# A hybrid decoder step on eight cores: the prompt memory's own keys and values as rounded three-pass units

**Profiler page.** The page is one execution under the profiler, slowest core; times in us unless marked ns, Lnnn a source line. Parts: engine busy times, 40 slices in busy tenths (PEclk is TensorE's granted clock), DMA queues, the critical chain, the costliest instruction groups (busy, mean ns, idle before and its releaser), DMA issues.

```text
span 1104.8 us, 11796 instructions; the slowest of 8 cores (1075.5 to 1104.8 us)
## 1 busy us (share of the span) xinstructions
PE 996.4 (90%) x4360; PEld 616.4 (56%) x4360; DVE 822.4 (74%) x844; ACT 613.0 (55%) x697; POOL 449.1 (41%) x213
## 2 busy tenths in 40 slices
PE   5999999878888788999989998899999999999996
PEld 3779877534544344545665554455554545555553
DVE  6974277797857969978346789678796868987666
ACT  6551410534425457657326775667574757776673
POOL 4352320337540663333003354535444535544342
PEclk9985899979988898999989999999999999999999
DMA  9513221734578776988509999999998979999993
GB/s 294 186 59 102 105 100 39 283 139 176 179 237 281 270 267 216 351 298 280 186 26 342 337 346 335 331 318 328 338 331 300 339 286 336 330 344 341 335 371 131
DMA packets 41921, 281.59 MB, mean 255 GB/s; under 512 B 5177, under 2 KB 6233, under 8 KB 9463
## 3 DMA queue, kind: packets, MB, share of 16 engines
q1 hardware_dynamic: 38904, 265.13, 69.5%
q0 software_dynamic: 2288, 12.25, 3.3%
q10 hardware_dynamic: 672, 3.46, 0.9%
HBM read 279.00 MB, written 1.82 MB: 254 GB/s over the span
## 4 chain that ended last, share of the span: by engine, by line
PE 42%; DVE 16%; issue 4%; POOL 4%; DMA 3%; ACT 3%; ACTq 0%; DVEq 0%; POOLq 0%
PE ps L958 41%; DVE ring_l L1700 11%; DMA ring<-in_w 3%; POOL ring_l L673 3%; ACT hi_tail L710 2%; PE ps L1224 1%; DVE mem_t L1381 1%; DVE ta_l L1381 1%; DVE h L1381 1%; DVE tg L1381 0%; POOL gwx L648 0%; DVE h L1390 0%; DVE m_ssd L1381 0%; DVE mix_h L1393 0%; ACT nat L710 0%
## 5 line engine op out<-in xcount | busy, mean ns | idle before, releaser
L710 ACT ACTIVATE hi_tail<-ring 128x1024 fp32r<-128x1024 f32 x416 | 435.8, 1061 | 212.0 <-PE ps L958 183.3
L1700 DVE TENSOR_TENSOR ring_l<-ring,hi_tail 128x1024 fp32r<-128x1024 f32 x308 | 476.4, 1591 | 93.6 <-ACT hi_tail L710 91.9
L673 POOL TENSOR_TENSOR ring_l<-ring,hi_tail 128x1024 fp32r<-128x1024 f32 x108 | 312.7, 2899 | 399.6 <-ACT hi_tail L710 399.6
L958 PE MATMUL ps<-hi_tail,ta_h 128*65 128x512 f32 x320 | 130.0, 406 | 14.2 <-POOL ring_l L673 8.5
L958 PE MATMUL ps<-hi_tail,ta_l 128*65 128x512 f32 x320 | 128.0, 400 | 0.0
L958 PE MATMUL ps<-ring_l,ta_h 128*65 128x512 f32 x320 | 127.7, 399 | 0.0
L958 PE MATMUL ps<-hi_tail,hid_h 128*65 128x512 f32 x256 | 101.3, 396 | 6.8 <-POOL ring_l L673 3.6
L710 ACT ACTIVATE hi_in<-ring 128x1024 fp32r<-128x1024 f32 (+1 forms) x38 | 36.9, 971 | 118.6 <-PE ps L958 110.8
L958 PE MATMUL ps<-hi_tail,hid_l 128*65 128x512 f32 x256 | 100.7, 393 | 0.0
L958 PE MATMUL ps<-ring_l,hid_h 128*65 128x512 f32 x256 | 100.6, 393 | 0.0
L600 POOL TENSOR_TENSOR ring_l<-ring,hi_in 128x1024 fp32r<-128x1024 f32 (+1 forms) x24 | 57.4, 2392 | 99.3 <-ACT hi_in L710 99.3
(11 more groups left out here) (346 smaller groups left out, 1543.2 us busy)
## 6 DMA issues: line engine op xcount, KB each, us to landing
ring<-in_w SPq DMA_DIRECT2D x235, 1024.0 KB, 8.5
ring<-in_w_mem SPq DMA_DIRECT2D x4, 1024.0 KB, 8.8
xp_t<-in_xp_t SPq DMA_DIRECT2D x8, 460.0 KB, 9.8
ring<-in_w_bc SPq DMA_DIRECT2D x4, 528.0 KB, 3.5
xn<-in_mem_n ACTq DMA_DIRECT2D x2, 1024.0 KB, 6.2
mem_t<-in_mem_t POOLq DMA_DIRECT2D x1, 2048.0 KB, 8.9
ring<-in_cache_kt SPq DMA_DIRECT2D x2, 1024.0 KB, 8.8
ring<-in_mem_n SPq DMA_DIRECT2D x2, 1024.0 KB, 7.5
```

Source lines behind the costliest of these rows:

```text
L673: pool.tensor_tensor(ring_l[sl][:, w], ring[sl][:, w], hi_tail[i % HB_TAIL][:].bitcast(F32), ALU.subtract).then_inc(s.lo_p, 1)
L710: act.activation(out, in_, func, **kw).then_inc(sm, 1)
L958: return pe.matmul(bank_ap, lhsT, rhs, start=start, stop=stop, skip_group_check=share)
L1700: v.tensor_tensor(ring_l[sl][:, w], ring[sl][:, w], hi_tail[i % HB_TAIL][:].bitcast(F32), ALU.subtract).then_inc(s.lo_v, 1)
```

**Starting point.**

- time, median of 2 runs: 1109.92 us (1109.45 to 1110.38)
- profiled execution, its own time: 1106.7 us
- its span on the slowest core (core 5): 1104.8 us
- spans of the eight cores: 1075.5 to 1104.8 us
- mean granted clock of the cores: 0.942 (core 5) to 0.975 (core 2) of full speed
- PE busy on core 5: 996.4 us (90%)
- DVE busy: 822.4 us (74%)
- ACT busy: 613.0 us (55%)
- POOL busy: 449.1 us (41%)
- read from HBM: 279.00 MB, 254 GB/s over the span

**Computes.**

```python
def memory_kv(mem, p):
    b, m, _ = mem.shape                      # (1, 256, 2048)
    mn = rmsnorm(mem, p['norm_mem_g'])
    k = (mn @ p['w_k']).reshape(b, m, XA_HEADS, XA_HEAD_DIM)
    v = (mn @ p['w_v']).reshape(b, m, XA_HEADS, XA_HEAD_DIM)
    return k, v
...
    h = h + mix.astype(h.dtype) @ p['w_out']
    q = (rmsnorm(h, p['norm_xa_g']) @ p['w_q']).reshape(b, t, XA_HEADS, XA_HEAD_DIM)
    s = jnp.einsum('bthd,bmhd->bhtm', q.astype(f32), mem_k.astype(f32)) * (XA_HEAD_DIM ** -0.5)
    prob = jax.nn.softmax(s, axis=-1)
    o = jnp.einsum('bhtm,bmhd->bthd', prob, mem_v.astype(f32)).reshape(b, t, D_MODEL)
    h = h + o.astype(h.dtype) @ p['w_o']
    xm = rmsnorm(h, p['norm_mlp_g'])
    h = h + jnp.square(jax.nn.relu(xm @ p['w_up'])) @ p['w_down']
```

**Patch.** The four units of the memory's own keys and values join the units that are split. ScalarE rounds their halves too, VectorE or GpSimd forms the rest, and `keys_values` calls `three` for each tile. The stationary operand is split as well, once, in four pieces during the projection `w_o`: ScalarE writes the rounded `mem_h`, VectorE writes `mem_l` over `mem_t`. The transfers are the same in size, number and order.

```diff
--- before.py
+++ after.py
@@ -93,8 +93,8 @@
 
 
 
-OTHERS = {U_CK: "cache_kt", U_CK + 1: "cache_kt", U_MN: "mem_n", U_MN + 1: "mem_n", u_cv(0): "cache_v", u_cv(1): "cache_v",
-          **{u_kv(q): "w_mem" for q in range(KG)}}
+OTHERS = {U_CK: "cache_kt", U_CK + 1: "cache_kt", U_MN: "mem_n", U_MN + 1: "mem_n", u_cv(0): "cache_v", u_cv(1): "cache_v"}
+W_MEM = [u_kv(q) for q in range(KG)]
 
 ROUNDED = [n for n in range(U_OUT, N_UNIT) if n not in OTHERS]
 SLOTS_IN, SLOTS = 4, 8
@@ -221,6 +221,7 @@
         xo_l = at("xo_l", [P, KT, OB], A_XO, F32R)
         A_MT = take(16384)
         mem_t = at("mem_t", [P, KT, NMEM], A_MT)
+        mem_l = at("mem_l", [P, KT, NMEM], A_MT, F32R)
         wx = at("wx", [P, 4, 768], A_MT)
         A_PO = take(IN_W * 4)
         po = at("po", [96, IN_W], A_PO)
@@ -302,6 +303,8 @@
         rm_row = at("rm_row", [P, NMEM], A_RT + 2048)
         p_t = at("p_t", [P, 2, NMEM], A_RT + 3072)
         ps_z = at("ps_z", [P, 2, XAH, R], A_RT + 5120)
+
+        mem_h = [at("mem_h%d" % i, [P, KT // 2, NMEM], x, F32R) for i, x in enumerate((A_RT, A_E + 8192))]
 
         A_GLU = take(8192)
         kvo = at("kvo", [P, 2, GW], A_GLU)
@@ -478,6 +481,8 @@
         s.ss_rdy = sem("ss_rdy")
         s.psz_ev = sem("psz_ev")
         s.relu_rdy = sem("relu_rdy")
+        s.mh_rdy = sem("mh_rdy")
+        s.ml_rdy = sem("ml_rdy")
         s.y_rdy = sem("y_rdy")
 
         s.po_out = sem("po_out")
@@ -558,7 +563,7 @@
                 elif TURN[n]:
                     last = max(i for i in range(n) if SLOT[i] == SLOT[n])
                     sp.wait_ge(s.used, 2 * (last + 1))
-                name = OTHERS.get(n, "w_bc" if 4 <= n < 8 else "w")
+                name = OTHERS.get(n, "w_bc" if 4 <= n < 8 else "w_mem" if n in W_MEM else "w")
                 i = seen[name] = seen.get(name, -1) + 1
                 width = 4 * BC if name == "w_bc" else 2048
                 sp.dma_start(slot(n)[:, 0:width], io[name][i]).then_inc(slot_in[SLOT[n]], 16)
@@ -896,6 +901,11 @@
             def rows_norm(L):
 
                 for n in range(4):
+                    if L == 1:
+                        hi_to(tail_end(U_O + 4 * n) + 5)
+                        act.wait_ge(s.used, 2 * U_O)
+                        k = 4 * (n % 2)
+                        go(mem_h[n // 2][:, k:k + 4, :], mem_t[:, 4 * n:4 * n + 4, :], ACT.Copy, s.mh_rdy)
                     hi_to(tail_end(RES_END[L] + RES_STEP[L] * n) + (7 if L and n < 3 else 3))
                     act.wait_ge(s.h_add, 4 * L + n + 1)
                     if L == 0 and n == 0:
@@ -1346,14 +1356,17 @@
             def keys_values(q):
 
                 u = u_kv(q)
-                pe.wait_ge(*arrived(u))
-                for k in range(4):
-                    for m in range(2):
-                        i = mm(ps[:, KV_BANK[m], :], mem_t[:, 4 * q + k, P * m:P * m + P], slot(u)[:, 512 * k:512 * k + 512],
-                               q == 0 and k == 0, q == KG - 1 and k == 3)
-                    if k % 2 == 1:
-                        i.then_inc(s.used, 1)
-
+                pe.wait_ge(s.ml_rdy, 4)
+                for hh in range(2):
+                    g = tail_end(u) - 1 + hh
+                    pe.wait_ge(*low_done(g))
+                    for k in (2 * hh, 2 * hh + 1):
+                        kk, w = 4 * q + k, slice(512 * (k % 2), 512 * (k % 2) + 512)
+                        for m in range(2):
+                            c = slice(P * m, P * m + P)
+                            i = three(ps[:, KV_BANK[m], :], mem_h[kk // 8][:, kk % 8, c], mem_l[:, kk, c],
+                                      hi_tail[g % HB_TAIL][:, w], ring_l[SLOT[u]][:, 512 * k:512 * k + 512], kk == 0, kk == KT - 1)
+                    i.then_inc(s.used, 1)
 
             for n in range(16):
                 m = 24 + n
@@ -1842,6 +1855,10 @@
                     nat_turned(19 + n, tb_h[:, 4 * n - 4:4 * n, :], tb_l[:, 4 * n - 4:4 * n, :])
             nat_turned(23, tb_h[:, 12:16, :], tb_l[:, 12:16, :])
             for n in range(4):
+                lo_to(tail_end(U_O + 4 * n) + 3)
+                v.wait_ge(s.mh_rdy, n + 1)
+                k, w = 4 * (n % 2), slice(4 * n, 4 * n + 4)
+                tt(mem_l[:, w, :], mem_t[:, w, :], mem_h[n // 2][:, k:k + 4, :].bitcast(F32), ALU.subtract, s.ml_rdy)
                 h_add(1, n)
                 if n:
                     h_turned(1, n - 1, 4)
@@ -1877,7 +1894,7 @@
 
 
 _IN = {
-    "w": (N_UNIT - 4 - len(OTHERS), P, 2048), "w_bc": (4, P, 4 * BC), "w_mem": (4, P, 2048), "gains": (P, 5, KT), "consts": (P, N_CST),
+    "w": (N_UNIT - 4 - len(OTHERS) - len(W_MEM), P, 2048), "w_bc": (4, P, 4 * BC), "w_mem": (4, P, 2048), "gains": (P, 5, KT), "consts": (P, N_CST),
     "xp_t": (P, KT, NT * WO), "xo_t": (P, KT, OB), "h": (OB, D), "mem_t": (P, KT, NMEM),
     "mem_n": (2, P, D), "s5_lam": (P, 3, NST), "s5_bp": (2, P, NST, 32), "s5_c": (2, P, NST, 32),
     "s5_bt": (2, P, NST, P), "rows_small": (ROWS_SMALL,), "rows5": (3, GW), "conv_rows": (5, 768), "sc_rows": (3, GW),
```

**After the run.** New time over old: 1.0149, so slower.

With the change the kernel takes 1130.68 us (median of 11 runs), before 1109.92 us (median of 10). These medians also hold runs in which the cores of one die were slowed at a lower clock; among the undisturbed ones the ratio is 1.0149, 95% interval 1.0098 to 1.0200: about 1.5% slower, some 16 us. The forecast was 1108 us, between 1098 and 1118.

The account below looks back on a forecast made before the run. In MLP up TensorE was taken to set the pace mostly, with VectorE's and GpSimd's low parts close behind. 1109.9 us less 5.5 gained, plus 2 for waits and 1.5 for the split, gave about 1108 us, between 1098 and 1118.

Parts of the forecast that it names:

- Most of the split's 6.4 us of VectorE should hide in `w_o`: In the projection before MLP up: four new VectorE pieces of 1.6 us each mostly hide, adding 1.5 us.
- TensorE gains about 1.4 us per unit: In MLP up: 24 three-pass matmuls take about 5.5 us against about 6.9 us plain; 5.5 us gained over four units.
- The plain unit is a breather: In MLP up: idle time of about 6 us per unit holds most new low parts; remaining waits cost 2 us.
- the sum: Whole kernel: 1109.9 us, less 5.5 gained, plus 2 for waits and 1.5 for the split, about 1108 us.
- It ends on the other side: Rival in MLP up: VectorE and GpSimd set the pace, low parts and splits become waits; about 1118 us, no separate chance.

**Why the prediction was wrong.**

The main cause: the split of the memory's rows was put where VectorE had to stand still for it. A kernel with this split, but with the memory's own keys and values still computed in plain float32 units, took 1.08% longer than before (interval 0.74 to 1.42%); the whole change costs 1.49%. The stage of the projection `w_o` grew from 51.4 to 65.7 us. With VectorE's four pieces moved five halves later, and nothing else changed, it was 54.7 us. The second cause lies in MLP up: the inserted units shifted which halves GpSimd gets, and the stretch from the first to the last of these units took 177.4 us, with GpSimd's turns held as before 168.5 us. With both edits the kernel took as long as before (ratio 1.0005, interval 0.9961 to 1.0049). The change stayed within 2%, as predicted, but on the slower side and outside the range.

- **Most of the split's 6.4 us of VectorE should hide in `w_o`; 1.5 us were counted.** This step failed. The stage grew by 14.3 us. There are two errors in it. The first is the slack: one window of 10 us in which VectorE was busy for 6.91 us was taken for the stage, but that window (710 to 720 us) lay behind it, in MLP up, and over `w_o` VectorE was busy for 45.59 of 52 us on core 0 with the transfers at full share. The second, and the larger, is that the split was priced as busy time alone. The order of the program matters more: VectorE waits for a piece of ScalarE's that stands behind a high half, and that half waits for a buffer that TensorE has yet to free. TensorE has at most five halves of lead, 1.4 us each. From the free buffer to the next low part there are 1.06 us for the high half, 0.96 for `mem_h`, 1.24 for `mem_l` and 3.29 for the low part itself, 6.6 us, while three halves in hand last about 4.2 us. The difference, 2.4 us, is the first wait of TensorE (2.6 us measured). At the other three, where one more low part, VectorE's addition to `h` and ScalarE's squares of `h` also stand ahead of the piece, it waited 3.4 to 3.6 us. On every core that is about 12.9 us of waits where there were 3.8 us before, and the lower clock behind them is the rest. Placed well, the same pieces cost 3.3 us in `w_o` and 1.3 us behind it, so the hidden share was sized too high even there.
- **TensorE gains about 1.4 us per unit.** Right in the main. A keys-and-values unit and the four units behind it took 18.03 us before and 16.73 us after where TensorE did not wait, 1.3 us less, 5.2 us over four. On precision the Trainium skill ("FP8 and Floating Point Precision", section "TensorE Precision Notes") says that true float32 takes four passes of the array. The trace agrees: a plain product of 512 columns took 0.86 us here (8 products, with two records each, in about 6.9 us), a rounded pass 0.23 us.
- **The plain unit is a breather that can hold most of the new low parts; 2 us were taken off the gain.** This step failed too, and not by the breather. With the change the stretch from the first to the last of these units grew by 5.5 us, where the sum had 3.5 us less. With GpSimd's turns held where they were, and both new halves of each unit on VectorE, it took 168.5 us, and 168.0 us with the later pieces as well: 3.4 and 3.9 us less than before in the mean, near the forecast, though single cores lie between 161 and 177 us. The failing part is one that the prediction did not look at. Every fourth half goes to GpSimd by a running count, and two inserted halves shift the turns. After an odd number of inserted units GpSimd's half fell behind the readout of a column block and took 6.42 us, and each such block took 13.7 instead of 11.4 us. TensorE's waits for GpSimd over that stretch of core 0 grew from 2.4 to 15.1 us. That the turns and not the two halves more on GpSimd did this is argued from which groups were slow (those behind an odd number of inserted units, on every core); no run separates the two.
- **It ends on the other side if VectorE and GpSimd pace MLP up, with waits and a lower clock, at about 1118 us.** The direction and the lower clock behind waits came true, the place only in part. 14.3 of the 20.1 us by which the stages grew arose in the projection before, and they came from the order of the work. A slow GpSimd half beside a busy VectorE is what the Trainium skill has in "GPSIMD Engine Reference", section "Key points": the two share their memory interfaces, and contend when VectorE's instruction has two inputs there. The trace agrees: both low parts are such instructions, and GpSimd's took 2.5 us in calm stretches and 6.4 us while VectorE ran five of its own one behind the other. Which engine pays goes by which started first: in the eight cores' traces of all six kernels no low part of VectorE took over 1.23 us unless GpSimd was at work when it started, and none of GpSimd's over 2.46 us unless VectorE was in an instruction with two inputs.

The sum of the kernel with both edits closes over the same stages: 3.3 us more in `w_o`, 1.2 us more up to the first keys-and-values unit, 3.9 us less from there to the last, 0.3 us more in MLP down and 0.2 us less before `w_o`. Together that is less than 1 us more. So even without the early pieces and the shifted turns this version of the change wins nothing: what TensorE gains pays for the split and its transition. This is read from one profiled execution of each kernel; the ratio of 1.0005 agrees.

**What to carry to other kernels.**

Price a new piece on a helper engine by its place as well as by its length: count how far the consumer's lead reaches, and what the longest chain of buffer, producer and piece is from the event that frees it. A cross-engine piece put in the program ahead of work that is due stops that work even where both engines have time. And where a running count deals work out to engines or buffers, look at what an insertion does to all that comes behind it; hold the count, or check the turns.

**What the runs showed of the hardware.**

- One low part (128 x 1024, two inputs, float32) took GpSimd between 2.3 and 8.1 us and VectorE between 1.2 and 3.5 us; the long ones started while the other engine was at work. GpSimd's of 6.4 us waited through four of VectorE's that followed each other (1.2 us each), and VectorE's fifth then took 3.4 us.
- In the traces of one kernel, the one with GpSimd's turns held, the stretch from the first to the last keys-and-values matmul differs by 15 us between cores (161.4 and 176.8 us) with the same program. The longest has waits for low parts at the ends of its groups, three on VectorE in 7.7 us and one on GpSimd in 7.6 us; what brings a core into them is open.
- A piece of the split on VectorE took 1.23 us each time directly behind a wait. Placed later, three of the four took 1.21 us and one 3.43 us, as GpSimd was at work when it started. It was still the better place, since VectorE no longer stood still ahead of the piece.
- After waits of 2.6 to 3.6 us TensorE ran its next 18 matmuls in 5.8 to 5.9 us instead of 4.2 us. Over `w_o` on core 0 its busy time grew by 5.0 us, beside 9.1 us of new waits: the lower clock added about half of what the waits themselves cost.
